# A decoder layer on eight cores: the causal mask's addition moved from TensorE to VectorE, decode rows' outputs on four column groups, and a different last group

**Profiler page.** One profiled execution on the slowest core, in us unless ns is written; L12 is line 12 of the kernel. 1 busy time (PEld: TensorE's weight loads), 2 busy tenths in 40 slices (PEclk: granted clock), 3 DMA queues, 4 the chain that ended last, 5 costly groups with the idle time before them and its releaser, 6 DMA issues.

```text
span 2566.2 us, 39959 instructions; the slowest of 8 cores (2531.4 to 2566.2 us)
## 1 busy us (share of the span) xinstructions
PE 2397.6 (93%) x13678; PEld 1112.2 (43%) x13678; DVE 1217.6 (47%) x2151; ACT 1018.3 (40%) x2161; POOL 196.7 (8%) x476
## 2 busy tenths in 40 slices
PE   5999869999999799899979999999999999999998
PEld 2444324444444344444434444444444444444443
DVE  3433233654565166436534436435654753754342
ACT  3231113562463165335513337426543652742111
POOL 1001000001002000100010100100010010000000
PEclk9999979999999899999989999999999999999999
DMA  7978894596866656855589655564664555656551
GB/s 160 219 203 170 227 266 171 119 296 194 227 210 182 205 195 162 271 196 208 190 203 275 216 206 180 178 222 167 226 243 140 208 197 211 207 170 233 186 179 66
DMA packets 94212, 512.17 MB, mean 200 GB/s; under 512 B 14160, under 2 KB 14576, under 8 KB 53632
## 3 DMA queue, kind: packets, MB, share of 16 engines
q1 hardware_dynamic: 86048, 460.70, 51.9%
q0 software_dynamic: 7248, 47.32, 12.1%
q10 hardware_dynamic: 720, 1.61, 0.3%
HBM read 487.80 MB, written 93.20 MB: 226 GB/s over the span
## 4 chain that ended last, share of the span: by engine, by line
PE 76%; DMA 14%; ACT 3%; DVE 3%; issue 2%; SPq 1%; POOL 0%; DVEq 0%; ACTq 0%; POOLq 0%
PE ps L639 39%; PE ps L682 19%; PE ps L763 6%; PE ps L741 4%; DMA x_mid<-xsb 3%; DMA xsb<-x_mid 2%; DMA ring<-scr_ff 2%; DMA ring<-w_ff 2%; PE psT L801 1%; PE psT L621 1%; DMA wmix<-scr_mi 1%; DMA arena<-swa_kT 1%; DMA xsb<-mem_prompt 1%; PE ps L778 1%; PE ps L816 1%
## 5 line engine op out<-in xcount | busy, mean ns | idle before, releaser
L639 PE MATMUL ps<-xF,ring 128*128 128x512 bf16 x5280 | 1212.3, 382 | 31.5 <-DMA ring<-scr_ff 12.1
L639 PEld LDWEIGHTS ps<-xF,ring 128*128 128x128 bf16 x5280 | 504.0, 98 | 631.7 <-issue 71.8
L682 PE MATMUL ps<-ring,gT 128*128 128x512 bf16 x2640 | 605.3, 383 | 1.5 <-DMA ring<-scr_ff 1.4
L1283 DVE SCALAR_TENSOR_TENSOR tb<-tb,ps 128x512 f32<-128x512 f32 x352 | 240.8, 684 | 474.8 <-ACT tb L1026 474.2
L1026 ACT ACTIVATE tb<-ps 128x512 f32<-128x512 f32 x352 | 209.9, 597 | 569.1 <-PE ps L639 557.6
L682 PEld LDWEIGHTS ps<-ring,gT 128*128 128x128 bf16 x2640 | 253.4, 99 | 301.6 <-issue 20.1
L1288 DVE TENSOR_TENSOR gT<-tb,ps 128x512 bf16<-128x512 f32 x330 | 226.8, 687 | 190.3 <-PE ps L639 167.5
L1006 ACT ACTIVATE junk<-ps 128x1024 bf16<-128x1024 f32 (+1 forms) x99 | 101.3, 1023 | 382.9 <-PE ps L682 311.5
L1583 POOL TENSOR_SCALAR stat<-stat 128x1 f32<-128x1 f32 (+1 forms) x200 | 44.2, 221 | 2017.1 <-ACT junk L987 1077.4
L763 PE MATMUL ps<-xM,wmix 128*128 128x512 bf16 x704 | 167.9, 382 | 20.7 <-DMA wmix<-scr_mi 18.7
L1097 ACT ACTIVATE arena<-ps,ust 128x256 bf16<-128x256 f32 (+1 forms) x384 | 175.8, 468 | 25.1 <-DVE ust L1365 24.9
(11 more groups left out here) (193 smaller groups left out, 1598.3 us busy)
## 6 DMA issues: line engine op xcount, KB each, us to landing
ring<-scr_ff SPq DMA_DIRECT2D x238, 1024.0 KB, 7.8
xsb<-x_mid SPq DMA_DIRECT2D x96, 512.0 KB, 5.8
xsb<-x_prompt SPq DMA_DIRECT2D x64, 512.0 KB, 5.9
x_mid<-xsb SPq DMA_DIRECT2D x48, 512.0 KB, 8.1
wmix<-scr_mi SPq DMA_DIRECT2D x18, 1024.0 KB, 8.7
wmix<-scr_mo SPq DMA_DIRECT2D x18, 1024.0 KB, 9.5
ring<-w_ff POOLq DMA_DIRECT2D x17, 1024.0 KB, 14.7
scr_ff<-ring SPq DMA_DIRECT2D x17, 1024.0 KB, 12.7
```

The costliest lines, as they stand in the source:

```text
L639: m = pe.matmul(ps[:, k, :], lhsT=w[:, kc, c0:c0 + 128], rhs=x[:, kc, :], start=kc == 0, stop=kc == 7)
L682: m = pe.matmul(ps[0:pn, pk + half, :], lhsT=lt, rhs=out_piece(n)[:, fc % 4, half * 512:(half + 1) * 512], start=fc == 0, stop=fc == NFC - 1)
L1283: i = dve.scalar_tensor_tensor(out=t, in0=t, scalar=1.0, in1=ps[:, banks_at.get(("g",) + key, 0), :], op0=ALU.add, op1=ALU.mult)
```

**Starting point.**

| what | value |
|---|---|
| time before, three runs | 2575.38, 2741.49, 2745.38 us (median 2741.49) |
| profiled execution: its own time, span of its slowest core | 2567.78 us, 2566.2 us |
| spans of the eight cores | 2531.4 to 2566.2 us |
| TensorE busy, share of the span | 2397.6 us, 93% |
| VectorE, ScalarE, GpSimd busy | 1217.6 (47%), 1018.3 (40%), 196.7 us (8%) |
| chain that ended last | TensorE 76%, DMA 14%, ScalarE 3%, VectorE 3% |

**Task.**

```python
def decoder_layer(x, lp, mk, mv, conv_buf, h0, swa_cache):
    x = x + 0.5 * rms_norm(swiglu(rms_norm(x, lp['ln_ffn1_pre']), lp['w_ffn1_in'], lp['w_ffn1_out']), lp['ln_ffn1_post'])
    xn = rms_norm(x, lp['ln_mix_pre'])
    q_swa, k_swa, v_swa, q_mem, x_rnn, g_rnn = jnp.split(xn @ lp['w_in'], IN_SPLITS, axis=-1)
    ...
    o = jnp.concatenate([o_swa, o_mem, o_rnn], axis=-1) @ lp['w_out']
    x = x + rms_norm(o, lp['ln_mix_post'])
    x = x + 0.5 * rms_norm(swiglu(rms_norm(x, lp['ln_ffn2_pre']), lp['w_ffn2_in'], lp['w_ffn2_out']), lp['ln_ffn2_post'])
    return x, nk, nv, new_conv, h_last

def swa_prompt(q, k, v, sinks):
    ...
    s = jnp.einsum('bnqkgd,bnskd->bnkgqs', qb, kk).astype(jnp.float32) * (HEAD_DIM ** -0.5)
    rel = (jnp.arange(S)[:, None] + S) - jnp.arange(2 * S)[None, :]
    band = (rel >= 0) & (rel <= WINDOW)
    ...
    p = sink_softmax(s, sinks.reshape(SWA_KV_HEADS, SWA_GROUP), mask)   # exp(s - logaddexp(logsumexp(s), sink))
    o = jnp.einsum('bnkgqs,bnskd->bnqkgd', p.astype(v.dtype), vv)
```

**Patch.**

1. The two mask products of each windowed-attention unit go. VectorE runs one combined instruction for each of the four heads instead of one maximum over all four: it adds the mask to the scores in PSUM with the sign turned round, writes them back, and takes the minimum with the negated sink into the bias of the exponential. One small addition follows where there were three small operations. ScalarE's exponentials use scale -1 and wait for the two heads of their half only.
2. The decode rows' output products, 44 of 512 columns into two banks, become 88 of 256 columns in four column groups of 32 (the 16 rows stand twice in gTs), into one bank. VectorE collects the four pieces with four copies, and the squares read the collected rows.
3. In the last pass the decode rows' group comes ahead of the last group of prompt rows. That last group's norm chain and store are cut into two halves of 512 columns.

```diff
 def out_subs(p):
     _, tiles, smp = PASSES[p]
-    return [(ti, s) for ti in tiles for s in range(4)] + ([(SMP, 0)] if smp else [])
+    out = [(ti, s) for ti in tiles for s in range(4)] + ([(SMP, 0)] if smp else [])
+    if p == len(PASSES) - 1:
+        out[-2:] = [out[-1], out[-2]]
+    return out
...
-    gTs = ab(8064, 176).rearrange("p (f b) -> p f b", f=NFC)
+    gTs = ab(8064, 352).rearrange("p (f b) -> p f b", f=NFC)
...
+                if ti == SMP:
+                    sample_out(p, b, job)
+                    return
...
-                        bk.take(pe, pk + h, (ss_done, job), (ytmp_done, job))
+                        bk.take(pe, pk + h, *(((ss_done, job), (ytmp_done, job)) if job != FINAL else ()))
...
+                if job == FINAL and b == 1:
+                    final_mm.then_inc(m, 0)
...
+        def sample_out(p, b, job):
+            last = job == last_job(p)
+            if b == 0:
+                bk.i += bk.i % 2
+                banks_at[("out",) + job] = bk.take(pe, bk.i % 4, (gathered, job))
+                bk.i += 2
+            k = banks_at[("out",) + job]
+            for fc in range((0, 6, 12, 17)[b], (6, 12, 17, NFC)[b]):
+                n = piece_no(p, 11 + fc // 4)
+                ring_sig(n).wait_ge(pe, n)
+                up_done.wait_ge(pe, (p, "sT", fc // 2))
+                for j in range(4):
+                    m = pe.matmul(ps[32 * j:32 * j + 32, k, 0:256], lhsT=gTs[:, fc, :], rhs=out_piece(n)[:, fc % 4, j * 256:(j + 1) * 256],
+                                  start=fc == 0, stop=fc == NFC - 1)
+                if fc % 4 == 3 and last:
+                    wout_mm.then_inc(m, (p, 11 + fc // 4))
+            if b == 3:
+                out_mm.then_inc(m, job)
...
-                m0 = 128 if blk(t, a) == 0 else 0
-                for b in SB:
-                    pe.matmul(ps[:, b, :].rearrange("p (b k) -> p b k", b=2)[:, :, m0:256], lhsT=ident[:],
-                              rhs=bass.AP(mask, m0, [[256, 128], [0, 2], [1, 256 - m0]]), start=True, stop=False, skip_group_check=True)
                 for jj in range(2):
                     for kv in range(2):
                         pr = slice(kv * 64, (kv + 1) * 64)
                         o0 = jj * 256 + (128 if blk(t, a) == 0 else 0)
                         m = pe.matmul(ps[:, SB[kv], o0:(jj + 1) * 256], lhsT=omixT[pr, 2 * jp + jj, q], rhs=kT[pr, k0:a * 128 + 256],
-                                      start=False, stop=True, skip_group_check=True)
+                                      start=True, stop=True)
...
+        def final_sq():
+            pk = banks_at.get(("out",) + FINAL, 0)
+            wait_junk()
+            for h in range(2):
+                (out_mm.wait_ge(act, FINAL) if h else final_mm.wait_ge(act, 0))
+                a = act.activation(out=junk[:, h * 512:(h + 1) * 512], in_=ps[:, pk + h, :], func=AF.Square, scale=2.0 / 32,
+                                   accum_out=fin[:, h:h + 1])
+                final_ss.then_inc(a, h)
+
         def sqp(job):
+            if job == FINAL:
+                return final_sq()
...
+            if ti == SMP and g != 1:
+                gathered.wait_ge(act, job)
+                src = halves(tmp_of(job)[0:pn])
+            else:
+                out_mm.wait_ge(act, job)
+                src = ps[0:pn, pk:pk + 2, :]
             wait_junk()
-            a = act.activation(out=halves(junk[0:pn]), in_=ps[0:pn, pk:pk + 2, :], func=AF.Square, scale=1.0 / 32 if g == 1 else 2.0 / 32,
+            a = act.activation(out=halves(junk[0:pn]), in_=src, func=AF.Square, scale=1.0 / 32 if g == 1 else 2.0 / 32,
...
-            max_done.wait_ge(act, (t, u))
+            max_done.wait_ge(act, (t, u, half))
...
-            if kind == "swa" and half == 0:
+            if kind == "swa" and half == 1:
+                max_done.wait_ge(act, (t, u, "s"))
                 i = act.activation(out=st[:, 2, :], in_=st[:, 1, :], func=AF.Exp)
                 exp_done.then_inc(i, (t, u, "s"))
             for c in range(2 * half, 2 * half + 2):
                 sc = ps[:, SB[c // 2], (c % 2) * 256 + c0:(c % 2 + 1) * 256]
-                i = act.activation(out=Pb[:, u % 2, c, c0:256], in_=sc, func=AF.Exp, bias=st[:, 0, c:c + 1], accum_out=st[:, 3, c:c + 1])
+                i = act.activation(out=Pb[:, u % 2, c, c0:256], in_=sc, func=AF.Exp, scale=-1.0 if kind == "swa" else 1.0,
+                                   bias=st[:, 0, c:c + 1], accum_out=st[:, 3, c:c + 1])
                 exp_done.then_inc(i, (t, u, c))
...
+        def final_rows():
+            pk = banks_at.get(("out",) + FINAL, 0)
+            t, x = tmp_of(FINAL), xs(FINAL)
+            for h in range(2):
+                final_ss.wait_ge(dve, h)
+                if h:
+                    i = dve.scalar_tensor_tensor(out=fin[:, 2:3], in0=fin[:, 0:1], scalar=16 * EPS, in1=fin[:, 1:2], op0=ALU.add, op1=ALU.add)
+                    final_step.then_inc(i, "v")
+                i = dve.tensor_tensor(out=t[:, h * 512:(h + 1) * 512], in0=ps[:, pk + h, :], in1=gpost[2][:, h * 512:(h + 1) * 512], op=ALU.mult)
+                final_step.then_inc(i, ("yg", h))
+            final_step.wait_ge(dve, ("yg", 1))
+            rstd_done.wait_ge(dve, FINAL)
+            x_in[xs_of[FINAL]].wait_ge(dve, FINAL)
+            for h in range(2):
+                c = slice(h * 512, (h + 1) * 512)
+                i = dve.scalar_tensor_tensor(out=x[:, c], in0=t[:, c], scalar=fin[:, 3:4], in1=x[:, c], op0=ALU.mult, op1=ALU.add)
+                final_step.then_inc(i, ("x", h))
+
         def res(job):
+            if job == FINAL:
+                return final_rows()
             _, g, ti, s = job
             pn = rows(ti)
             t = tmp_of(job)
             pk = SB[0] if g == 1 else banks_at.get(("out",) + job, 0)
             rstd_done.wait_ge(dve, job)
             c_in[3 + g].wait_ge(dve, "gpost")
+            if ti == SMP and g != 1:
+                src = halves(t[0:pn])
+            else:
+                src = ps[0:pn, pk:pk + 2, :]
+                if tmp_prev[job] is not None:
+                    res_done.wait_ge(dve, tmp_prev[job])
+            i = dve.scalar_tensor_tensor(out=halves(t[0:pn]), in0=src, scalar=st3(job)[2][0:pn],
+                                         in1=halves(gpost[g][0:pn]), op0=ALU.mult, op1=ALU.mult)
+            ytmp_done.then_inc(i, job)
+
+        def gather(job):
+            out_mm.wait_ge(dve, job)
             if tmp_prev[job] is not None:
                 res_done.wait_ge(dve, tmp_prev[job])
-            i = dve.scalar_tensor_tensor(out=halves(t[0:pn]), in0=ps[0:pn, pk:pk + 2, :], scalar=st3(job)[2][0:pn],
-                                         in1=halves(gpost[g][0:pn]), op0=ALU.mult, op1=ALU.mult)
-            ytmp_done.then_inc(i, job)
+            k = banks_at.get(("out",) + job, 0)
+            for j in range(4):
+                i = dve.tensor_copy(out=tmp_of(job)[0:DB, j * 256:(j + 1) * 256], in_=ps[32 * j:32 * j + DB, k, 0:256])
+            gathered.then_inc(i, job)
...
-            i = dve.tensor_copy(out=gTs[:, 2 * b:2 * b + 2, :], in_=psT[:, 0:2 * DB].rearrange("p (f b) -> p f b", f=2))
+            i = dve.tensor_copy(out=gTs[:, 2 * b:2 * b + 2, :].rearrange("p f (r b) -> p f r b", r=2),
+                                in_=bass.AP(psT, 0, [[1024, 128], [DB, 2], [0, 2], [1, DB]]))
...
-                sc = ps[:, SB[0]:SB[1] + 1, :].rearrange("p a (b k) -> p (a b) k", b=2)[:, :, c0:256]
-                i = dve.tensor_reduce(out=st[:, 4, :], in_=sc, axis=AX.X, op=ALU.max)
-                l_done.then_inc(i, (t, u, "mx"))
-                l_done.wait_ge(dve, (t, u, "mx"))
+                for c in range(4):
+                    h = 4 * (c // 2) + 2 * jp + c % 2
+                    sc = ps[:, SB[c // 2], (c % 2) * 256 + c0:(c % 2 + 1) * 256]
+                    i = dve.tensor_tensor_reduce(out=sc, in0=sc, in1=mask[:, c0:256], scale=-1.0, scalar=sinkn[:, h:h + 1], op0=ALU.add,
+                                                 op1=ALU.min, accum_out=st[:, 0, c:c + 1])
+                    if c % 2:
+                        max_done.then_inc(i, (t, u, c // 2))
+                max_done.wait_ge(dve, (t, u, 1))
                 sk = bass.AP(sinkb, 2 * jp, [[8, 128], [4, 2], [1, 2]])
-                mx = st[:, 4, :].rearrange("p (a b) -> p a b", a=2)
-                i = dve.tensor_tensor(out=mx, in0=mx, in1=sk, op=ALU.max)
-                l_done.then_inc(i, (t, u, "m"))
-                l_done.wait_ge(dve, (t, u, "m"))
-                dve.tensor_tensor(out=st[:, 1, :].rearrange("p (a b) -> p a b", a=2), in0=sk, in1=mx, op=ALU.subtract)
-                i = dve.tensor_scalar(out=st[:, 0, :], in0=st[:, 4, :], scalar1=-1.0, scalar2=None, op0=ALU.mult)
+                i = dve.tensor_tensor(out=st[:, 1, :].rearrange("p (a b) -> p a b", a=2), in0=sk,
+                                      in1=st[:, 0, :].rearrange("p (a b) -> p a b", a=2), op=ALU.add)
```

(49 more changed lines are left out.)

**Outcome.** Run time went down by 1.3%.

The changed kernel took 2538.17, 2542.33 and 2546.22 us, beside 2574.15 and 2575.38 us of the kernel before: a ratio of 0.9874, with a 95% interval of 0.9836 to 0.9911, or 1.3% faster. The forecast was 2530 us, 38 us less than the 2567.78 us of the profiled execution before. (Runs in which some cores ran at a lower clock are left out of every ratio here.)

A forecast was written before the change was run, and what follows sets the result against it. TensorE, busy 93% of the span in fixed order, was taken as the bound. Mask 27, decode groups 12, lost cover -2 and end 1 sum to 38 us of 2567.8, giving 2530 us, between 2500 and 2575.

The forecast's parts named there:

- the largest term: TensorE, windowed-attention units: dropping 124 mask product instances at 0.22 us each gains 27 us.
- VectorE's price: VectorE, each attention unit: four combined instructions of about 0.42 us plus a 0.16 us addition, against about 1.9 us before.
- The slower kernel that was feared: VectorE: combined instruction of 1 us or more frees gate and up banks late; 96 us, time 2626; slower by over 2%: 0.07.
- the 2 us for the lost cover: Behind the decode groups: they covered the norm chain of the group ahead, which holds the next banks; 2 us returned.
- 12 us from the two decode groups: TensorE, decode rows' output products: four column groups cut each of two runs from 9.66 to 3.5 us, 12 us gained.
- 11 were forecast: Decode groups and last group together: 12 us gained, 2 us lost cover, 1 us gained at the end.
- the mean of 93% for the whole span: TensorE was taken as the limit where the change acts, being busy for 93% of the span in fixed order.
- one microsecond was forecast: End of the span: the last group's norm chain in halves saves 2 us, a larger store gives back 1.

**Why the forecast of 38 us came out as 32.**

**The direction and the largest term held.** The mask products were said to cost TensorE 27 us, because its fixed order is what bounds the kernel. With only the mask moved to VectorE the kernel took 0.9901 of the time before (0.9879 to 0.9924), 25 us less: this is the main cause of the measured gain. A unit holds TensorE for 0.432 us less than before (64 units: 27.6 us), the price of two products of 512 columns at 0.22 us. Where TensorE is the limit on all cores (passes 8 to 12, half of the units), 14 to 15 us arrive in full.

**VectorE's price was sized nearly right, and does not matter.** It was taken as 0.42 us for each head and about 1.9 us for a unit, as before; measured are 0.41 us from head to head and 2.03 us for a unit against 1.84. The 0.41 us agree in part by luck: one instruction takes 0.488 us, and only because one overlaps the next does a head cost less. The 0.2 us more for each of 64 units reach no product: TensorE's waits in passes 8 to 12 are no longer than before (11.8 us against 13.0 on core 0). The slower kernel that was feared, with gate and up banks freed late, did not come.

**The step that failed is the 2 us for the lost cover.** The sum took 12 us from the two decode groups and gave 2 us back ("I take off 2 us"), because such a group had been cover for the norm chain of the group ahead of it, which holds the banks that come next. The mechanism was right, but it cost 9 us and not 2, and 2.3 of them came through the clock, which the sum had at nothing. The products themselves shrank by 7.1 us each (9.66 to 2.59), a little more than the 6.2 forecast. Behind the first group TensorE then waited 5.1 us for those banks, where it had not waited before, and the next 16 products took 2.3 us longer at a lower clock (means of eight cores): 7.4 us, so nothing was kept. In the last pass a new wait of 1.7 us for banks came, and 4.6 to 5.9 us were kept. The decode groups and the last group alone took 0.9973 of the time before (0.9949 to 0.9996), 7 us where 11 were forecast; 11 us would be 0.9957, inside that interval, so it is these steps that decide. With the first group put back into its old form the wait was gone, the 16 products took 3.57 us again, and pass 1 ended 198.8 us behind the last prompt group's products, as in the changed kernel.

**Why the cover was worth so much.** The banks come free with VectorE's scaling of the last prompt group. VectorE works in order, and ahead of that scaling stands the addition of the group before, which waits for its rows, 6.7 us before and 6.8 us after. So the scaling did not move: it ended 7.9 us behind the last prompt group's products before and 7.6 us after. That is 1.9 us before the end of the old decode products and 4.9 us behind the end of the new ones (means of eight cores). VectorE at this place, before and then after (timelines of DVE, core 0; the decode products ended at 291.54 and 283.20 us):

```profile
288.15 1.23 DVE L1275 TENSOR_TENSOR xsb<-xsb,tb 128x1024 f32<-128x1024 f32 x1 [6.42 <-DMA xsb<-x_prompt]
289.49 1.28 DVE L1266 SCALAR_TENSOR_TENSOR tb<-ps,stat,gpost 128x1024 f32<-128x1024 f32 x1
```

```profile
286.39 1.23 DVE L1355 TENSOR_TENSOR xsb<-xsb,tb 128x1024 f32<-128x1024 f32 x1 [5.91 <-DMA xsb<-x_prompt]
287.72 1.28 DVE L1335 SCALAR_TENSOR_TENSOR tb<-ps,stat,gpost 128x1024 f32<-128x1024 f32 x1
```

So 1.9 us was the most that a shorter group could keep there, and the lower clock took that too. The trace before held this margin, and its page shows where TensorE is not the limit:

```profile
PE   5999869999999799899979999999999999999998
```

The head of pass 1 lies in the fifth of the 40 slices and at the start of the sixth, which have 8 and 6 tenths; the prediction used the mean of 93% for the whole span instead.

**What the rows wait for.** The queue of SyncE issues their loads in order, and a load into a buffer waits until the store of earlier rows from it has landed: from 255 to 320 us the queue waited 43.0 us for such stores (core 0). With other buffers for two of the row loads the wait for weights ahead of the third chunk fell from 9.1 to 5.7 us, and that chunk started 2.9 us earlier; the wait behind the decode group stayed (5.5 us). No run freed the rows that this wait hangs on, so that the stores alone make them late is not shown.

**The end was a little better than said.** For the last group's norm chain and store in halves one microsecond was forecast, and 1.7 came: 8.4 us from the last product to the end of the span became 6.7.

**The sum.** Mask 25 us for 27, decode groups and last group 7 us for 11: together 32 us, which is the measured 0.9874 of 2575 us. The median of the three times, 2542.33 us, lies 12 us above the 2530 that were forecast. Some 6 of these are the missing gain; the other 7 are the base, since the 38 us were taken from an execution of 2567.78 us and the runs of the kernel before took 2574.15 and 2575.38. All three times lie between the 2500 and 2575 us that were given.

**What to carry to other kernels.**

Before a product is made shorter, look at what releases the next product behind it, and when that came in the trace before. The margin between the two is the most that can be kept: here 1.9 us of the 7.1 removed. So cost each instance of a repeated piece of work by its own stretch, not by the mean busy share. A row buffer that is loaded again while its store is in flight also holds all that stands behind it in an in-order queue, weights for the next stage included.

**What the runs showed of the hardware.**

The new idle time at the head of pass 1 cost a second time, through the clock. The first chunk's 16 products took 3.57 us at a granted clock of 1.00 of full speed in the kernel before, where TensorE came to them from the decode products without a pause. In the changed kernel they took 5.83 us at 0.61, a mix of the two levels of 1.2 and 2.4 GHz, behind an idle time of 5.1 us (means of eight cores). With the first decode group in its old form it was 3.57 us at 1.00 again.

In all six profiled executions one core of every two neighbours (0 and 1, 2 and 3, ...) was 11 to 42 us longer than the other, and which one changed from execution to execution. The difference lies in passes 0 to 7 (before: 493.7 against 483.7 us in passes 0 and 1, 1002.5 against 985.5 in passes 2 to 7, and 791.7 against 791.5 in passes 8 to 12). The Trainium skill ("HBM Reference", Specifications (TRN2)) says that the two cores of a domain share its bandwidth; the pairing agrees with that, but no run here shows the cause.
